# Sample rows of the value projections on column groups, a shorter last norm, and group B's bias added by VectorE

**Trace summary.** How to read it: one execution, slowest core, us unless ns; L and a number is a source line. 1 busy time by engine, 2 the same in 40 slices (tenths; PEclk the granted TensorE clock), 3 DMA queues, 4 the chain that set the end, 5 groups by cost and what they waited for, 6 DMA issues and landing times.

```text
span 420.5 us, 8191 instructions; the slowest of 8 cores (417.5 to 420.5 us)
## 1 busy us (share of the span) xinstructions
PE 406.7 (97%) x3425; PEld 384.8 (91%) x3425; DVE 164.9 (39%) x348; ACT 128.8 (31%) x281; POOL 53.6 (13%) x75
## 2 busy tenths in 40 slices
PE   9899999999999999999999999999999999999992
PEld 8799989897999899889987889999999999999991
DVE  2557375463663394676234453621111100000035
ACT  2656453734432163343124443231111100000022
POOL 0003371120042000110273000000000000000032
PEclk9999999999999999999999999999999999999998
DMA  6997778550005310004410399888888838787501
GB/s 167 282 279 258 210 189 265 131 154 0 16 2 209 106 51 2 16 1 151 120 63 14 113 284 364 274 271 259 268 280 261 273 124 286 230 284 293 206 2 57
DMA packets 25941, 71.61 MB, mean 170 GB/s; under 512 B 3664, under 2 KB 9912, under 8 KB 25904
## 3 DMA queue, kind: packets, MB, share of 16 engines
q1 hardware_dynamic: 22544, 64.57, 47.4%
q0 software_dynamic: 2976, 6.22, 5.6%
q10 hardware_dynamic: 384, 0.29, 0.2%
HBM read 69.43 MB, written 3.32 MB: 173 GB/s over the span
## 4 chain that ended last, share of the span: by engine, by line
PE 86%; DVE 6%; DMA 3%; ACT 3%; issue 0%; SPq 0%; DVEq 0%; ACTq 0%
PE scores L1674 34%; PE projected L1133 11%; PE projected L1135 10%; PE projected L1134 10%; DMA keys_turned<-x_turned 3%; PE projected L1190 3%; PE turned L1315 3%; PE projected L1333 3%; PE projected L1369 2%; PE scores L1695 2%; PE scores L1291 2%; DVE work L1006 1%; PE scores L1282 1%; PE projected L1357 1%; DVE w_keys_lo L900 1%; PE projected L1344 1%
## 5 line engine op out<-in xcount | busy, mean ns | idle before, releaser
L1133 PE MATMUL projected<-w_values_hi,x_hi 128*128 128x256 f32 (+5 forms) x240 | 68.1, 285 | 1.8 <-DVE x_lo L840 1.6
L1135 PE MATMUL projected<-w_values_hi,x_lo 128*128 128x256 f32 (+5 forms) x240 | 66.6, 279 | 0.0
L1134 PE MATMUL projected<-w_values_lo,x_hi 128*128 128x256 f32 (+5 forms) x240 | 66.5, 278 | 0.0
L1674 PE MATMUL scores<-h_times_gain,weight_ring 128*128 128x144 f32 x512 | 63.0, 286 | 0.0
L1674 PE MATMUL scores<-hidden,weight_ring 128*128 128x144 f32 x512 | 62.9, 286 | 0.0
L1674 PEld LDWEIGHTS scores<-h_times_gain,weight_ring 128*128 128x128 f32 x512 | 62.9, 190 | 0.0
L1674 PEld LDWEIGHTS scores<-hidden,weight_ring 128*128 128x128 f32 x512 | 62.8, 190 | 0.0
L1133 PE MATMUL projected<-x_hi,w_keys_hi 128*128 128x260 f32 x192 | 55.5, 289 | 0.5 <-DVE queries_turned L917 0.5
L1135 PE MATMUL projected<-x_hi,w_keys_lo 128*128 128x260 f32 x192 | 54.1, 282 | 0.0
L1134 PE MATMUL projected<-x_lo,w_keys_hi 128*128 128x260 f32 x192 | 54.1, 282 | 0.0
L1133 PEld LDWEIGHTS projected<-w_values_hi,x_hi 128*128 128x128 f32 (+1 forms) x240 | 42.2, 176 | 4.4 <-DVE x_lo L840 2.1
(11 more groups left out here) (250 smaller groups left out, 578.2 us busy)
## 6 DMA issues: line engine op xcount, KB each, us to landing
weight_ring<-w_up SPq DMA_DIRECT2D x32, 512.0 KB, 4.8
weight_ring<-w_down SPq DMA_DIRECT2D x32, 512.0 KB, 5.8
weight_ring<-w_v SPq DMA_DIRECT2D x8, 512.0 KB, 5.7
work<-x_rows SPq DMA_DIRECT2D x8, 512.0 KB, 8.3
weight_ring<-w_q SPq DMA_DIRECT2D x8, 512.0 KB, 6.3
weight_ring<-w_out SPq DMA_DIRECT2D x8, 512.0 KB, 10.9
weight_ring<-w_ple_gate SPq DMA_DIRECT2D x8, 512.0 KB, 6.5
weight_ring<-w_k SPq DMA_DIRECT2D x6, 512.0 KB, 9.8
```

The costliest lines, as they stand in the source:

```text
L1133: nc.tensor.matmul(out, ah, bh, start=first, stop=False)
L1134: nc.tensor.matmul(out, ah, bl, start=False, stop=False)
L1135: return nc.tensor.matmul(out, al, bh, start=False, stop=last)
L1674: last = nc.tensor.matmul(product_bank(step), w[:, (k % KD) * P:(k % KD) * P + P], operand[:, k, :], start=k == 0, stop=k == blocks - 1)
```

**Starting point.**

- time, median of 3 runs: 421.23 us (420.76 to 421.73)
- the profiled execution: 422.3 us, its span 420.5 us
- PE busy: 406.7 us, 97% of the span
- DVE, ACT, POOL busy: 164.9, 128.8, 53.6 us
- DMA: 71.61 MB, 170 GB/s over the span
- chain that ended last: PE 86%, DVE 6%, DMA 3%, ACT 3%
- granted TensorE clock: 0.993 to 0.995 of full speed on the eight cores

**Reference program.**

```python
xn = rmsnorm(x, g_attn)
q, k, v (A, B, C, D) = split(xn @ w_in)            # 1024 prompt rows, 16 sample rows with a cache
a_out = stick_breaking(...)                         # group A
b_out = softmax([q k / 8 + rel_bias, sink]) @ v     # group B: window of 128, rel_bias added to the scores
c_out = rmsnorm(diff_attention(...))                # group C
d_out = forgetting_attention(...)                   # group D, gates from w_in too
h = x + concat(a_out, b_out, c_out, d_out) @ w_out
h = h + square(relu(rmsnorm(h) @ w_up)) @ w_down
h = h + sigmoid(h @ w_ple_gate) * (p @ w_ple_proj)
y = rmsnorm(h, g_final)                             # prompt (1024 rows), sample (8 x 16 rows)
```

**Modification.**

1. The 16 sample rows of the values of each group no longer come from 24 float32r matmuls. `sample_parts` multiplies the own columns of x (float32, 32 columns, the last 16 of them the sample's) by the unsplit weights in the ring; the eight feature blocks go to four groups of 32 PSUM partitions, two blocks to each. ScalarE copies the four parts to SBUF, and one float32 matmul with a picker, `sum_sample_parts`, adds them. The ring's value tiles are held until `sample_parts` has run. The sample tile comes first among a group's values (between the seventh and the eighth in group A), and there are four more steps that take turns on the two projection banks.
2. Group B's bias is added by VectorE, from PSUM to SBUF, instead of by an identity matmul in PSUM; maximum and exponential then work on SBUF.
3. In the last norm the squares are summed with the squares as weights, so that the sums stand on 128 partitions in two columns; root and reciprocal work on two columns, and matmuls of the broadcast column with the identity turn them back, into two banks. VectorE multiplies from PSUM, GpSimd from a copy that ScalarE makes. The last block of squares goes to the sum directly.
4. The order of steps changes a little: the attention of A and of B, the filling in B, the loads of the rows of x, and the turning of the first norm's factors.

```diff
@@ attention_steps, schedule
-            out.append((t + (y - u if g == "A" else 0), 1, ("X", g, y)))
-            late = (y - u) * (1 if g == "A" else 0.1)
+            out.append((t + (2 * (y - u) if g == "A" else 0), 1, ("X", g, y)))
+            late = (y - u) * (2 if g == "A" else 0.1)
...
-            out += [v[6], ("SR", 1), ("E", 6), ("SQ", 3), v[7], ("SR", 3), ("E", 7), ("SQ", 4), ("SQ", 5), v[8], ("E", 8), ("SQ", 6), ("SQ", 7)]
-            out += [k[0][3], ("W", "k", g, 1), ("SQ", 8), q[0], ("SR", 5), q[1], ("SR", 7), ("R",), k[1][0], ("W", "v", nxt, 0), ("RT",), ("AS", 0)]
-            out += [k[1][1], ("AS", 1), ("W", "v", nxt, 1), k[1][2], ("LV",), k[1][3]]
+            out += [v[6], ("SR", 1), ("E", 6), ("SQ", 3), v[8], ("E", 8), v[7], ("SR", 3), ("E", 7), ("SQ", 4), ("SQ", 5), ("VS", g), ("E", 9), ("SQ", 6), ("SQ", 7)]
+            out += [k[0][3], ("W", "k", g, 1), ("SQ", 8), q[0], ("SR", 5), q[1], ("SR", 7), ("R",), k[1][0], ("W", "v", nxt, 0), k[1][1], ("RT",), ("AS", 0)]
+            out += [k[1][2], ("AS", 1), ("W", "v", nxt, 1), k[1][3], ("LV",)]
...
-            v = v[:2] + [("W", "k", g, 0)] + v[2:]
+        if g == "B":
+            return [v[0], v[2], v[1]] + k[0] + [("VS", g)] + q
+        v = [v[8], v[0], v[1], ("VS", g), ("W", "k", g, 0)] + v[2:8]
...
-    b = attention_steps("B", {0: 8, 2: 10, 4: 12}, {0: 11.5, 1: 11.5, 2: 14, 3: 14, 4: 16}, {0: 15.5, 2: 15.5, 4: 18})
+    b = attention_steps("B", {0: 8, 2: 10, 4: 12}, {0: 11.5, 1: 11.5, 2: 14, 3: 14, 4: 16}, {0: 15.5, 2: 15.5, 4: 17})
...
-    others = [("PLE", n) for n in range(3)] + [s for n in range(5) for s in (("HALF", n), ("PLE", n + 3))] + [("HALF", n) for n in range(5, KD)]
+    others = [("PLE", n) for n in range(6)] + [("HALF", 0), ("PLE", 6), ("HALF", 1), ("PLE", 7)] + [("HALF", n) for n in range(2, KD)]
@@ tile_used
                 eng.wait_ge(w_split, sum(x <= n for x in SPLIT))
+                if name == "w_v":
+                    eng.wait_ge(p_full, PROJ["V", GROUPS[at // 2], 8] + 1)
@@ pe_steps
+                def sample_parts(step):
+
+                    g, out = step[1], bank(step)
...
+                    for k in range(KD):
+                        t = TILES.index(("w_v", 2 * GROUPS.index(g) + k // 4, True))
+                        pe.wait_ge(w_in[t % RING], 16 * (t // RING + 1))
+                        rows, x = slice(32 * (k % 4), 32 * (k % 4) + 32), xown[:, k, OWN - 32:]
+                        first = k % 4 * 2 * P
+                        last = nc.tensor.matmul(out[rows, at:2 * P], x, ring[:, t % RING, first + at:first + 2 * P], start=k < 4, stop=k >= 4, skip_group_check=True)
+                        if g == "D":
+                            last = nc.tensor.matmul(out[rows, 2 * P:2 * P + 4], x, wf[:, k, :], start=False, stop=k >= 4, skip_group_check=True)
+                    last.then_inc(p_full, 1)
+
+                def sum_sample_parts(step):
...
+                    nc.tensor.matmul(bank(step)[0:DEC_S, w], vpick[:, :], vpart[:, w], start=True, stop=True).then_inc(p_full, 1)
@@ scores, group B
-                        pe.wait_ge(bias_done[g], 1)
...
-                            nc.tensor.matmul(scores_of(g, y), QT[x][rows, y // 2, 0:P], KT[x][rows, 0, OWN0 - P:SEQ], start=True, stop=False, skip_group_check=True)
-                        for _, y, _ in lanes:
-                            nc.tensor.matmul(scores_of(g, y), ident, bias[:, window_head(y), :], start=False, stop=True, skip_group_check=True).then_inc(s_full, 1)
+                            nc.tensor.matmul(scores_of(g, y), QT[x][rows, y // 2, 0:P], KT[x][rows, 0, OWN0 - P:SEQ], start=True, stop=True, skip_group_check=True).then_inc(s_full, 1)
@@ dve_steps, attend, group B
+                        src = scores_of(g, u)
+                        if u < SAMPLE:
...
+                            nc.vector.tensor_tensor(probs(g, u), src, bias[:, window_head(u), :], ALU.add).then_inc(score_read_sem(g, u), 1)
+                            scores_read(dve, g, u)
+                            src = probs(g, u)
+                        nc.vector.tensor_reduce(bmax[:, u:u + 1], src, AX.X, ALU.max, negate=True).then_inc(b_max, 1)
@@ the loads of the rows of x
+                            for t in (4, 6, 5):
+                                x_rows(t)
                         elif n == 5:
-                            for t in (4, 6, 5, 8, 7):
+                            for t in (7, 8):
@@ the last norm: ScalarE, VectorE, TensorE
+                        w = OWN if x == 0 else 2
+                        nc.scalar.activation(r[:, x, 0:w], NS[x][:, 0:w], ACT.Sqrt, scale=1.0 / D, bias=eps[:, :]).then_inc(res_root, 1)
...
+                    act.wait_ge(res_turned, 2)
+                    nc.scalar.copy(r[:, 1, :], PB[0][:, 0:OWN]).then_inc(res_rows, 1)
...
-                    own_rstd(1)
+                    dve.wait_ge(res_root, 2)
+                    nc.vector.reciprocal(r[:, 1, 0:2], r[:, 1, 0:2]).then_inc(res_rstd, 1)
+                    dve.wait_ge(res_turned, 1)
...
+                        nc.vector.tensor_tensor(sg[:, lo:hi, :], sg[:, lo:hi, :], NS[0][:, 0:OWN].unsqueeze(1).broadcast_to((P, hi - lo, OWN)), ALU.mult).then_inc(y_done, 1)
...
+                    def sum_last_total():
+
+                        pe.wait_ge(res_total[1], KD - 2)
+                        for n, at in enumerate((0, DEC_S)):
+                            nc.tensor.matmul(NS[1][:, n:n + 1], total[:, at:at + P], ones[:, 0:1], start=n == 0, stop=False, skip_group_check=True)
+                        pe.wait_ge(last_sq, 2)
+                        for n, at in enumerate((0, DEC_S)):
+                            last = nc.tensor.matmul(NS[1][:, n:n + 1], sq[:, KD - 1, at:at + P], ones[:, 0:1], start=False, stop=True, skip_group_check=True)
+                        last.then_inc(res_sum[1], 1)
+
+                    def turn_last_rstd():
+
+                        pe.wait_ge(res_rstd, 2)
+                        for out in (NS[0], PB[0]):
+                            nc.tensor.matmul(out[:, 0:P], r[:, 1, 0:1].broadcast_to((P, P)), ident, start=True, stop=True)
+                            nc.tensor.matmul(out[:, P:OWN], r[:, 1, 1:2].broadcast_to((P, P)), ident[:, P - DEC_S:], start=True, stop=True, skip_group_check=True).then_inc(res_turned, 1)
```

More of the change, by code:

```diff
@@ L117, in value_tiles, with sample_values, last_values @@
     return (6, 7, 8) if g == "B" else range(9)
+def sample_values(g):
+    return ("VS", g)
+def last_values(g):
+    return ("V", g, 7)
 def key_blocks(g):
@@ L207, in project @@
         return out + ([("FT",)] if g == "D" else [])
-    a = attention_steps("A", {0: 0, 2: 6, 4: 11}, {0: 4, 1: 5, 2: 10, 3: 11, 4: 15}, {0: 6, 2: 12, 4: 16})
+    a = attention_steps("A", {0: 0, 2: 6, 4: 11}, {0: 4, 1: 6, 2: 10, 3: 12, 4: 15}, {0: 7, 2: 14, 4: 16})
     c = difference_steps()
     d = attention_steps("D", {0: 1, 2: 3, 4: 5}, {0: 2.5, 1: 2.5, 2: 4.5, 3: 4.5, 4: 7}, {0: 4, 2: 6, 4: 8})
-    b = attention_steps("B", {0: 8, 2: 10, 4: 12}, {0: 11.5, 1: 11.5, 2: 14, 3: 14, 4: 16}, {0: 15.5, 2: 15.5, 4: 18})
+    b = attention_steps("B", {0: 8, 2: 10, 4: 12}, {0: 11.5, 1: 11.5, 2: 14, 3: 14, 4: 16}, {0: 15.5, 2: 15.5, 4: 17})
     def merge(items, steps, out):
@@ L220, in merge @@
                 out.append(item)
-                if item[0] not in ("V", "K", "Q", "PLE", "HALF"):
+                if items and items[0] == ("VS", "B"):
+                    out.append(items.pop(0))
+                if item[0] not in ("V", "K", "Q", "PLE", "HALF") or item in (("V", "B", 8), ("PLE", 0), ("PLE", 1)):
                     continue
@@ L249, in encoder @@
         SCHED = schedule()
-        PROJ = numbered(s for s in SCHED if s[0] in ("V", "K", "Q", "TAB", "F", "FT", "O", "PLE", "HALF", "HN"))
+        PROJ = numbered(s for s in SCHED if s[0] in ("V", "VS", "K", "Q", "TAB", "F", "FT", "O", "PLE", "HALF", "HN"))
         SPLITS = numbered(s for s in SCHED if s[0] == "W")
@@ L364, in encoder @@
             rstd = sb("x_rstd", [P, TOK], until=early)
+            vpart, vpick = sb("sample_values_in_four_parts", [P, 2 * P + 4], until=early), sb("sample_row_picker", [P, DEC_S], until=early)
             xsum, rcol = sb("x_squares_sums", [P, 9], until=early), sb("x_rstd_columns", [P, 9], until=early)
@@ L392, in encoder @@
             d_max = sem("forget_max")
-            b_max, b_top, b_sink, b_sum = (sem("window_" + n) for n in ("max", "max_with_sink", "sink_exp", "sum"))
+            b_max, b_top, b_sink, b_exp, b_sum = (sem("window_" + n) for n in ("max", "max_with_sink", "sink_exp", "exp", "sum"))
             r_done = sem("row_recip_done")
@@ L558, in store_values @@
                     x, at = BUF[g], (P if g == "B" else 0)
-                    evacuated(pool, ("V", g, 8))
+                    evacuated(pool, sample_values(g))
+                    evacuated(pool, last_values(g))
                     if g == "A":
@@ L645, in pool_steps @@
                             store_keys(step[1])
```

(89 more changed lines are left out.)

3 lines of the change are left out of this document (1 added, 2 removed).

**Estimate beforehand.** The prediction took TensorE, busy for 97% of the span, as the bound. Sample rows 4.2, group B's bias 2.1 and the last norm 1.1 us sum to 7.4; less 0.4 for new waits, it forecast 414.2 us, range 412.6 to 417.2.

**Effect.** The kernel needs nearly the same time, 0.4% less.

| | before | after |
|---|---|---|
| time, median of 6 | 420.94 us (419.97 to 421.73) | 419.68 us (417.71 to 479.37) |
| ratio, 95% interval | | 0.996 (0.9942 to 0.9978), 1.7 us less |
| median core, mean over the executions | 417.6 us | 415.1 us |
| slowest core, mean over the executions | 419.0 us | 417.5 us |

What follows compares the result with a forecast made beforehand.

Steps and rivals of the forecast that it cites:

- 4.2 us for the sample rows of the values on column groups: Values' sample rows: parts on four overlapping column groups give back 1.3 us each in A and C, 0.9 in D, 0.7 in B.
- 2.1 us for group B's bias: Group B: two pieces of four bias instructions, 1.06 us each, leave TensorE's queue.
- VectorE's four additions in group B: Group B's bias on VectorE: the additions were claimed to be shadowed by the filling; no cost was put on them.
- 0.4 us taken off for all new waits: Group A's ring, query tiles loaded some 6 us before use, and other new waits: 0.4 us off the gain.
- The norm's term, 1.1 us: Last norm: reciprocal from 1.05 to about 0.15 us, turning back about 0.5; multiplications start 1.1 us earlier.
- the rival (column groups that do not overlap): Sample rows: parts 3.4 us a group, 4.1 dearer in all, query wait about 1; time about 423; slower given 0.03.

**Why the prediction was wrong.**

**The work that was to leave did leave.** The forecast took 4.2 us for the sample rows of the values on column groups and 2.1 us for group B's bias. From start to start the traces show 4.4 and 2.0 us. Four groups of 32 columns run side by side: 16 instructions of 256 columns took 1.07 us, while such an instruction on the whole array took 0.265 us in the kernel before (group B's bias). In the Trainium skill, "TensorE: Matmul & The Clock Gate", section "Measured speedup vs the span model", three column tiles ran 2.38 times as fast; here sixteen instructions took about a quarter of 16 x 0.265 = 4.2 us, so the trace agrees in kind and shows nearly the full gain of four. Also right: VectorE's four additions in group B bring no wait that the profile names.

**The step that failed: 0.4 us taken off for all new waits.** The main cause of the small gain is that 3.4 of the 6.4 us taken from TensorE came back before the output products (they start 3.0 us earlier, at 257.5 and not 260.5 us on the median core), and that the slowest core lost more than the others. Two new waits cost 3.3 us together: with both taken out and the work unchanged the ratio to the kernel before was 0.9882 and not 0.996, 5.0 us less and not 1.7.

*The full bank in group C.* The new sum needs one of the two projection banks (the places in PSUM that the projections take turns on), ScalarE has to read it, and ScalarE works in order. Timeline of core 2 of the changed kernel (start, us; L1225 the sum, L774 to L778 and L848 the attention of group A, L750 the reading of a value tile):

```profile
75.89 0.60 PE L1225 MATMUL projected<-ple_values_in_four_parts,sample_row_picker 128*16 128x256 f32 x2
...
76.36 1.02 ACT L774 ACTIVATE work<-scores 128x1024 f32<-128x1024 f32 x1
...
77.42 1.06 ACT L776 ACTIVATE work<-work 128x1024 f32<-128x1024 f32 x1
...
78.51 1.06 ACT L778 ACTIVATE work<-work 128x1024 f32<-128x1024 f32 x1
...
79.47 1.04 ACT L848 ACTIVATE work<-work 128x1024 f32<-128x1024 f32 x1
80.42 0.45 ACT L750 ACTIVATE values<-projected,x_rstd_columns 16x256 f32<-16x256 f32 x1
...
80.92 0.39 PE L1166 MATMUL projected<-w_values_hi,x_hi 128*128 128x256 f32 x1 [1.30 <-ACT values L750]
```

The sum is there at 76.5 us and is read at 80.4, behind four activations; the next value tile but one finds no bank, and TensorE stands 1.46 us from start to start, on every core. A smaller wait of 0.4 us of the same kind is in group D. With the sum put ahead of the attention step, one line of the schedule, this wait went and the kernel took 416.4 us, 4.3 us under before; the median core was 1.6 us shorter. Part of the 4.3 us may be that the wait of group A, told next, was short in that kernel too: 0.6 us at most in its profiled execution, by no edit of it.

*The held ring in group A.* The value tiles of the weights now stay in the ring until the parts have run, and the two query tiles take their places. The forecast saw this, said that the tiles would be asked for some 6 us before their use, and took too little for it: on core 4, which did not wait, the interval was 6.3 us, but the two tiles landed after 6.4 us on core 4 and after 9.5 us on core 0 (median of the two). On core 0 the engine's queue and then the queries:

```profile
41.58 0.80 SPq L1559 DMA_DIRECT2D weight_ring<-w_q  x2
...
50.69 5.77 PE L1248 MATMUL projected<-x_own_normed,weight_ring 128*128 128x144 f32 x32 [2.62 <-DMA weight_ring<-w_q]
```

Over the eight cores the gap before the queries was 0.12 to 2.94 us, in one and the same execution. The time is that of the slowest core, so it takes the worst of eight. And a wait of this length can cost more than itself. Core 0 in four stretches that follow each other, and one inside them (us, length, busy us of PE, PEld, DVE, ACT, POOL, granted clock, DMA share, GB/s):

```profile
40.00:50.00 10.00, 8.07 (x70) 6.60 (x69) 4.61 (x14) 4.52 (x9) 2.96 (x2) 1.00 0.89 247
50.00:52.50 2.50, 1.81 (x7) 1.84 (x8) 0.47 (x1) 0.00 (x0) 0.00 (x0) 0.61 1.01 314
52.50:56.00 3.50, 3.50 (x24) 3.50 (x24) 1.43 (x2) 1.15 (x2) 2.59 (x3) 0.79 0.57 200
56.00:60.00 4.00, 4.00 (x35) 4.00 (x34) 2.32 (x5) 1.66 (x4) 4.00 (x7) 1.00 0.90 264
50.60:53.90 3.30, 3.21 (x13) 3.24 (x14) 0.00 (x0) 0.33 (x1) 0.50 (x1) 0.50 0.91 314
```

After 2.6 us of standing the granted clock fell to 0.50, the lower of its two levels (1.2 GHz), and the 32 query instructions took 5.77 us; on core 1, which had waited as long, it was 1.00 in the same stretch, and they took

```profile
51.31 4.16 PE L1248 MATMUL projected<-x_own_normed,weight_ring 128*128 128x144 f32 x32 [2.66 <-DMA weight_ring<-w_q]
```

4.16 us. So core 0 paid 2.6 + 1.6 = 4.2 us. Against core 2, which waited for 0.2 us, its first query starts 2.4 us later and its output products 4.0 us later; the rest of its 4.5 us is in the last norm. The Trainium skill, "TensorE: Matmul & The Clock Gate", section "What's actually happening", has the clock let down when the engine was idle and given back by activity; the rows of core 0 show both, and core 1 that an equal wait need not bring the fall. With the query tiles asked for 2 us earlier, between the rows of x, no core waited, the slowest core lay 0.9 us above the median one in place of 2.4, and the kernel took 417.5 us, 3.7 us under before. With group A's tile and the loads around it left as they were before the change, and so no hold, the kernel took 418.0 us (ratio 0.9944), no more than the changed one: the 1.3 us that the new tile saves in group A were lost again.

That the late landing of the query tiles is the cause is shown; that the hold alone makes it is not. The changed order of loads also puts three loads of rows of x ahead of the query tiles. With all rows behind them the first tile landed 3.1 to 6.3 us after it was asked for, in place of 6.0 to 9.0, but then ScalarE waited for the rows, held a bank, and the kernel was as slow as before the change (ratio 1.0002). No run changed the hold or the order of loads alone.

How much each costs in time is less sure than what it is. Against the changed kernel as it was measured, the bank costs 2.6 and the hold 2.0 us; a kernel that differs from the changed one in its last norm only, and had the same median core, measured 0.9945, and against it they are 2.0 and 1.3 us. Read from the traces, the bank costs every core 1.5 us and the hold 1.1 us in the mean of the cores (gap before the queries less 0.12); the median core became shorter by 1.6 us without the first and by only 0.4 us without the second, which is in part a longer last norm (9.1 us in place of 8.85).

**The norm's term, 1.1 us, was mis-sized: it is worth about nothing.** The forecast sized VectorE's start alone (0.6 us earlier, not 1.1) and left out that GpSimd multiplies the last two blocks. Its factors come from a second pair of matmuls and a copy by ScalarE, and it starts 0.2 us later than before, so its store became the last. The tail from the last gate matmul to the end is 8.85 us in the mean and was 8.97. With the old norm put back the kernel was not slower (ratio 0.9945 against 0.996), and the median core the same 415.1 us. In addition, TensorE has to work again after standing, and on some cores the granted clock has fallen to 0.50 by then: in the changed kernel on core 0, from 412.4 us, whose tail is 9.44 us against 8.74 on six others. In the kernel with both waits out, core 0 and core 7 show the same turning matmuls as

```profile
405.97 0.49 PE L1762 MATMUL turned<-constants_in_sbuf,rms 128*128 128x128 f32 x2 [0.61 <-DVE rms L1718]
```

```profile
407.94 0.79 PE L1762 MATMUL turned<-constants_in_sbuf,rms 128*128 128x128 f32 x2 [0.61 <-DVE rms L1718]
```

and their tails are 8.7 and 9.6 us. The old norm was 9.0 on all. With both waits out the tail is 9.0 us in the mean, no shorter than the old norm's, and longest on the slowest core; the old norm in that kernel was not tried.

**What is left.** With both waits out 5.0 us are there of the 7.4 that the forecast's terms add up to; the norm explains 1.1 of the rest. A weighing of group A that now follows the second query product at once waits 1.0 us from start to start until VectorE has read the query bank; the output products of the filling, one behind another since the reordering, have become 0.65 us dearer. Against that, some 2.4 us of old waits are gone in the trace of core 2 (before the gate sums 0.99, before the turning of the first norm's factors 0.46, two others 0.96). What remains is small intervals at changes from one kind of matmul to another, 0.2 us in place of 0.12, of which the change brings many. These last items were read from the traces and not tried.

**The range** of 412.6 to 417.2 us was too narrow for this: the kernel took 419.7 us; the range allowed for one wait and not for the worst of eight cores. The way, faster, was right, and the rival (column groups that do not overlap) was not what happened. Its price was too low besides: it put 3.4 us a group for the 16 instructions one behind another, and by the bias instruction's 0.265 us they are 4.2 us.

**What to carry to other kernels.**

When TensorE is busy 97% of the time, ask of each instruction taken out what its replacement needs from others: here a turn on one of two banks, whose reader works in order behind long attention steps, and a ring place held longer. Compare the slack of a load with the spread of its landing over all cores, not with its median, since the slowest core is the time and a stall of 2 to 3 us was charged again as a halved clock on some cores and not on others. When a tail is shortened, follow every engine that ends in it, not only the first one to start.

**What was not expected of the hardware.**

- One wait of 2.6 us cost 1.6 us more by the clock on core 0 and nothing on core 1 in the same execution. In the kernel with all rows of x behind the query tiles two of eight cores show the same fall to 0.50: core 7 after a wait of 2.4 us, core 4 after waits of 0.8 and 1.9 us with 4.2 us of work between them.
- VectorE's two multiplications of 128x432 took 0.61 and 1.19 us in the old norm, with both operands in SBUF and GpSimd's multiplication of 1.14 us begun in the first; in the new one, with an operand in PSUM, they took 0.60 us each, and GpSimd's 0.79. The Trainium skill, "SBUF — State Buffer", section "Summary: rules for kernel authors", has the two engines block each other when VectorE has two operands in SBUF. The rows agree: on core 0 of the kernel before, GpSimd's ends at 413.95 us, and VectorE's second, begun at 413.22 us, ends at 414.41, 0.46 us behind it. No run had the same operands without GpSimd beside them, and the shorter multiplications brought no time, since GpSimd's start came later.
